# Rotary step of the q and k heads in batches of four, with the crossed halves on ScalarE, and fewer weight tiles in the second state input

## The diff under test

The rotary step takes four heads at once. ScalarE writes the crossed halves of four heads, one with its sign turned, into a buffer (`swap_halves`), and VectorE then needs three wide operations (`rotate`): times sine, times cosine, sum. The first batch stands ahead of `skip(0)`, the third after the fifth copy of the second state input on ScalarE. The second state input carries four weight tiles a group and not six, so that it holds blocks 50 and 51; block 52 follows it, and the attention holds 24 units, from block 53 on, and not 22. The attention's operations on VectorE start two scan steps later, after the second step of the scan and not ahead of the first.

```diff
 def attend_units(u):
-    return (22 * u + 9) // 18
+    return (24 * u + 9) // 18
...
-s5_in(1, 50, 6)
+s5_in(1, 50, 4)
 pe.wait_ge(bu_copied, 64)
...
-w_in_blocks(53, 1)
+w_in_blocks(52, 1)
...
-    w_in_unit(54 + j // 2, j % 2)
+    w_in_unit(53 + j // 2, j % 2)
...
+def swap_halves(b):                       # ScalarE
+    act.wait_ge(qnormed, 4 * b + 4)
+    if b:
+        act.wait_ge(qroped, 4 * b)
+    heads = proj[:, K + 4 * b:K + 4 * b + 4, :]
+    af(acc[0:HD // 2], heads[HD // 2:HD], ACT.Copy, scale=-1.0)
+    af(acc[HD // 2:HD], heads[0:HD // 2], ACT.Copy).then_inc(qswapped, 1)
...
 def bu(half):
     for v in range(2 * HALF):
...
-        if half == 1 and v in (9, 13, 17):
-            highs_to(103 + v // 4 - 2)
+        if half == 1 and v in (9, 17, 25):
+            highs_to(103 + v // 8 - 1)
+        if half == 1 and v == 5:
+            swap_halves(2)
...
 highs_to(100)
+swap_halves(0)
 evac_gates(49, 1)
 highs_to(101)
+swap_halves(1)
 act.wait_ge(y_ready, 4)
 highs_to(102)
 bu(1)
...
 act.wait_ge(units, 106)
 coefficients(1)
-evac_gates(50, 4)
+evac_gates(50, 3)
...
-evac_gates(54 + j // 2, 1)
+evac_gates(53 + j // 2, 1)
...
+def rotate(b):                            # VectorE
+    tiles = proj[:, K + 4 * b:K + 4 * b + 4, :]
+    dve.wait_ge(qswapped, b + 1)
+    turned = tmp[:].rearrange("p (k t) -> p k t", t=T)
+    st.mark(tt(turned, turned, sinq.unsqueeze(1).to_broadcast([P, 4, T]), ALU.mult))
+    st.link(tt(tiles, tiles, cosq.unsqueeze(1).to_broadcast([P, 4, T]), ALU.mult))
+    tt(tiles, tiles, turned, ALU.add).then_inc(qroped, 4)
 lows_to(100)
+dve.wait_ge(qnormed, NHK)
+rotate(0)
 skip(0)
 lows_to(101)
-dve.wait_ge(qnormed, NHK)
-for t in range(12):
-    tile, buf = proj[:, K + t, :], th[:, t % 2, :]
-    if t >= 2:
-        dve.wait_ge(qroped, t - 1)
-    st.mark(stt(buf[0:HD // 2], tile[HD // 2:HD], -1.0, sinq[HD // 2:HD], ALU.mult, ALU.mult))
-    st.link(tt(buf[HD // 2:HD], tile[0:HD // 2], sinq[0:HD // 2], ALU.mult))
-    st.link(tt(tile, tile, cosq, ALU.mult))
-    tt(tile, tile, buf, ALU.add).then_inc(qroped, 1)
-    if t % 2:
-        lows_to(min(102 + t // 2, 105))
+rotate(1)
+lows_to(102)
+rotate(2)
+lows_to(105)
...
 def attend(n):                            # called with n = 0, 1, ... 34 between the scan's steps
-    u = n // 2
-    if n % 2 or u > 2 * NH:
+    u = n // 2 - 1
+    if n % 2 or u < 0 or u > 2 * NH:
         return
```

More of the change, by code:

```diff
@@ L420, in build @@
         one_hot_made, qinv_ready, qinv_spread = sem("one_hot_made"), sem("qinv_ready"), sem("qinv_spread")
-        qroped = sem("qroped")
+        qroped, qswapped = sem("qroped"), sem("qswapped")
         x_gained, x_gained_act = sem("x_gained"), sem("x_gained_by_act")
```

## The computation

```python
def rope(x, pos):                      # rotary step, heads of 128
    ...
    x1, x2 = xf[..., :half], xf[..., half:]
    return jnp.concatenate([x1 * cos - x2 * sin, x2 * cos + x1 * sin], axis=-1)

def trunk_layer(...):
    proj = rmsnorm(x, norm_mix) @ w_in
    u, q, k, v, qi, ki, wi, gl = jnp.split(proj, ...)
    q = rope(rmsnorm(q.reshape(nb, s, N_HEADS, HEAD_DIM), q_norm), pos)      # 8 heads
    k = rope(rmsnorm(k.reshape(nb, s, N_KV_HEADS, HEAD_DIM), k_norm), pos)   # 4 heads
    ...
    y_att = attend(q, k, v, qi, ki, wi, pos)
    y_ssm, h_re, h_im = s5_scan(u, h0_re, h0_im, ...)   # h = a * h + b @ u, y = c @ h + d * u
    ...
    merged = gates[:, :, 0] * (y_ssm @ w_branch[0]) + gates[:, :, 1] * (y_att @ w_branch[1])
    x = x + merged @ w_out
    ...
```

## Where the time went without the edit

| | |
|---|---|
| time, median of 3 runs | 3014.46 us (3014.34 to 3015.56) |
| span of the profiled execution | 3013.6 us |
| TensorE busy | 2976.0 us, 99% |
| VectorE busy | 1966.5 us, 65% |
| ScalarE busy | 1249.4 us, 41% |
| TensorE clock granted | 9 of 9 tenths in all 40 slices |
| TensorE waits, whole span: L912 (transpose of the probabilities) for L1275 | 6.1 us, 10 times |
| TensorE waits: L790 (state input) for L1679 (`skip`) | 1.2 us, 2 times |
| TensorE waits: L807 (`s5_out`) for L1285 | 0.7 us, 2 times |

### Profiler output for the unedited kernel

The page is one execution under the profiler, slowest core; times in us unless marked ns, Lnnn a source line. Parts: engine busy times, 40 slices in busy tenths (PEclk is TensorE's granted clock), DMA queues, the critical chain, the costliest instruction groups (busy, mean ns, idle before and its releaser), DMA issues. The chain is left out here.

```text
span 3013.6 us, 58619 instructions
## 1 busy us (share of the span) xinstructions
PE 2976.0 (99%) x23480; PEld 2851.8 (95%) x23480; DVE 1966.5 (65%) x3145; ACT 1249.4 (41%) x1763; POOL 253.7 (8%) x239
## 2 busy tenths in 40 slices
PE   8999999999999999999999999999999999999999
PEld 7988888999999999999999888889999999999999
DVE  7669788577665545555576697985776565455653
ACT  4443334543544333434344433344444543333332
POOL 4420001300000000000034200013000000000000
PEclk9999999999999999999999999999999999999999
DMA  7557444755655655556555573446555556455564
GB/s 263 170 156 200 138 143 162 235 169 174 201 181 182 202 167 180 182 183 206 185 203 172 159 200 122 155 165 221 181 182 191 184 182 202 163 183 183 181 207 137
DMA packets 150623, 546.45 MB, mean 181 GB/s; under 512 B 19872, under 2 KB 25632, under 8 KB 149952
## 3 DMA queue, kind: packets, MB, share of 16 engines
q1 hardware_dynamic: 137728, 507.40, 50.6%
q0 software_dynamic: 12096, 35.67, 4.7%
q10 hardware_dynamic: 640, 1.16, 0.1%
HBM read 536.95 MB, written 7.21 MB: 181 GB/s over the span
## 5 line engine op out<-in xcount | busy, mean ns | idle before, releaser
L1840 DVE TENSOR_TENSOR w_ffn_low<-ring_ffn,w_ffn_high 128x1024 fp32r<-128x1024 f32 (+1 forms) x480 | 638.6, 1331 | 457.1 <-ACT w_ffn_high L1344 457.1
L1344 ACT ACTIVATE w_ffn_high<-ring_ffn 128x1024 fp32r<-128x1024 f32 (+1 forms) x480 | 548.0, 1142 | 641.8 <-PE main L1053 638.9
L1051 PE MATMUL main<-x_ffn_high,w_ffn_high 128*128 128x264 f32 x2816 | 791.7, 281 | 0.0
L1052 PE MATMUL main<-x_ffn_low,w_ffn_high 128*128 128x264 f32 x2816 | 791.3, 281 | 0.0
L1053 PE MATMUL main<-x_ffn_high,w_ffn_low 128*128 128x264 f32 x2816 | 791.3, 281 | 0.0
L1051 PEld LDWEIGHTS main<-x_ffn_high,w_ffn_high 128*128 128x128 f32 x2816 | 526.6, 187 | 0.1
L1052 PEld LDWEIGHTS main<-x_ffn_low,w_ffn_high 128*128 128x128 f32 x2816 | 526.6, 187 | 0.1
L1053 PEld LDWEIGHTS main<-x_ffn_high,w_ffn_low 128*128 128x128 f32 x2816 | 526.6, 187 | 0.0
L1051 PE MATMUL main<-hidden_high,w_ffn_high 128*128 128x264 f32 x1408 | 395.6, 281 | 0.0
L1052 PE MATMUL main<-hidden_low,w_ffn_high 128*128 128x264 f32 x1408 | 395.6, 281 | 0.0
L1053 PE MATMUL main<-hidden_high,w_ffn_low 128*128 128x264 f32 x1408 | 395.6, 281 | 0.0
(11 more groups left out here) (375 smaller groups left out, 4819.1 us busy)
## 6 DMA issues: line engine op xcount, KB each, us to landing
ring_ffn<-in_w_up SPq DMA_DIRECT2D x352, 512.0 KB, 3.3
ring<-in_w_in SPq DMA_DIRECT2D x260, 512.0 KB, 3.9
ring_ffn<-in_w_down SPq DMA_DIRECT2D x128, 704.0 KB, 4.1
ring<-in_w_br SPq DMA_DIRECT2D x64, 512.0 KB, 3.2
ring<-in_w_out SPq DMA_DIRECT2D x64, 512.0 KB, 3.3
w_low<-in_w_in POOLq DMA_DIRECT2D x20, 512.0 KB, 6.9
ring<-in_w_glu SPq DMA_DIRECT2D x16, 512.0 KB, 3.9
out_x<-x SPq DMA_DIRECT2D x7, 528.0 KB, 5.9
```

The source lines that it names most:

```text
L1051: mm(out, wfh[:, slot, w], high[:, kk, :], start=kk == 0, stop=False)
L1052: mm(out, wfh[:, slot, w], low[:, kk, :], start=False, stop=False)
L1344: af(wfh[:, s, 0:cols], ring_ffn[:, s, 0:cols], ACT.Copy).then_inc(high_ready, 1)
L1840: tt(wfl[:, s, 0:cols], ring_ffn[:, s, 0:cols], wfh[:, s, 0:cols].bitcast(F32), ALU.subtract).then_inc(low_ready, 1)
```

## Timing with the edit

New time over old: 1.0067, so slower.

The changed kernel takes 3035.11 us (median of 4 runs, 3034.62 to 3036.84) against 3014.87 us before: ratio 1.0067, 95% interval 1.0055 to 1.008. It is 20.2 us slower. The profiled execution's span is 3035.0 us, before 3013.6.

What follows compares the result with a forecast made beforehand. TensorE was taken as the bound, busy 99% of the span. Coefficients 3.5 us late, plus 1.3 in the attention, less about 1.8 back, gave 3 us a layer, 6 in all: 3020 us, range 3010 to 3025.

Steps and rivals of the forecast that it cites:

- What bounds the kernel: Whole kernel: TensorE, busy 99% of the span, is the bound; its work is the same, only its idle time can change.
- The stall in the state input: Second state input: TensorE's third group stalls 3 us, later groups up to 1 more; coefficients start 3.5 us late.
- The attention: Attention: the two-step later start costs 1.3 us more, about 1.8 us comes back at the last transpose.
- a gain of 0.5 us a layer: Attention: 1.3 us more from the later start, set against about 1.8 us back at the last transpose.
- The other side: State input and attention: no stall, scan no later, added units cover waits, 3006.5 us; faster by over 0.2% given 0.15.
- the direction, slower: Whole kernel: slower by over 0.2%, chance 0.45.

## Review

### Why the prediction was wrong

**Main cause.** The change opens two holes in TensorE's work in each layer, and around each its granted clock falls to half. The first: ScalarE's third swap of head halves sits inside the second state input, waits there 0.85 us for a rotation on VectorE, takes 2.2 us itself, and holds back two copies that TensorE's third group needs (2.80 us idle, 4.2 us in that input with the smaller waits). With only that swap and its rotation moved behind the input the kernel took 3027.7 us in place of 3035.1. The second: the attention's first head comes two scan steps later on VectorE, while TensorE has three weight units to do between unit 105, which the scan waits for, and the attention's first transpose, and not four as before; it idles 4.0 us. With that delay alone undone the kernel took 3023.5 us. With only the moved units and the delay, and no batched rotation, it took 3026.8, with the same idle 4.0 us; each of those two alone cost 0.6 and 1.9 us. Of the 21.4 us between the two spans, 8 to 9 are lost to the clock and the rest is idle time of TensorE, 12.4 us of it in these waits.

**What bounds the kernel.** Said: TensorE, so that only its idle time can change, as its work is the same. Half right: TensorE is the bound, but the work is the same only at the same clock. The clock was left out of the sum altogether, and it is 8 to 9 of the 21 us. The clock row of the kernel before reads 1.00 throughout, with waits of at most 1.2 us in these stretches. Its trace had one hint, at the very start: behind the wait of 7.5 us for the first weights the first matmul took 0.81 us and the next ones started 0.44 us apart, and later ones of the same line took 0.39 and started 0.22 apart. The clock row reads 1.00 there too, so the cause of that is not shown. The Trainium skill, "TensorE: Matmul & The Clock Gate", section "Part 1: The HAM clock gate (the "warmup" mystery)", says that the array's clock is halved when it has been idle and restored by work, 1.2 GHz and 2.4 GHz; the trace agrees: 0.50 or 1.00 in the narrow windows, other values only where it changed within one, and the starts of two matmuls in a row 0.22 us apart against 0.12.

**The stall in the state input.** Said: the second rotation ends at 384.3, the copies at 387.1, a stall of 3 us and up to 1 more. Right: 384.0, 386.96 and 2.80, and 4.2 us in all. Its consequence was priced too low: the input ended at 403.67 and not 401.8, as the third group and the start of the fourth ran mostly at the low clock, and the coefficients came 5.3 us late and not 3.5.

**The attention.** Said: beginning two steps later costs 1.3 us net, two more units fill TensorE's waits, VectorE's chain still ends last, and 1.8 us comes back at the last transpose. This is the step that failed. The sum had a gain of 0.5 us a layer here; with the later start alone undone the changed kernel was 11.8 us faster, 5.9 a layer. VectorE's last reciprocal came 7.5 us late (509.02 less 501.54), no longer the end of the chain: TensorE took the transpose that waits for it at 513.4, over 4 us after it, because it was itself behind. It had idled 4.04 us ahead of the first transpose and run the next unit in 6.15 us in place of 3.73. From 439.0 to 518.4 us TensorE was busy 78.71 of 79.4 us. The sum had looked at the pace of the loop and at its last head, and never asked how much work TensorE had left ahead of the first. Before, from the end of unit 105 (403.7) to the first transpose (420.3) TensorE had four units of 3.6 us and the small work. After the change it has three, from 410.4 on, done at 422.7, while the first probabilities must come through the coefficients and five scan steps, not three: the transpose could start at 426.8. The traces read as if each of the two edits alone lived on one and the same slack, the 4.18 us that VectorE used to wait for the first logits: the later head fills it, and the shorter row of units takes the logits forward. In neither of the kernels with one of the edits alone did VectorE wait ahead of its first head (413.12 and 410.45), so with both edits the slack is needed twice.

**The other side.** Said: with no stall the filled waits would give 3006.5 us. With the moved units alone the kernel took 3015.7 us: the waits ahead of the transposes fell from 6.1 to 3.6 us, but groups of four tiles are so short that ScalarE's copies with a high part among them make TensorE wait, 3.5 us more over both layers. The likeliest time of 3020 us and the range up to 3025 were too low; the direction, slower, had been given 0.45.

### What to carry to other kernels

Where a loop on another engine feeds TensorE, check its first pass by itself: what work stands on TensorE between its last common point with that loop and the first result it needs, and how long the other engines take over the same stretch. Moving filling work behind the first need, or starting the feeder later, may be free alone and dear together. And price a hole on a fully busy TensorE with the slow clock that may follow: here 12.4 us more of waits came with 8 to 9 us lost to the clock.

Work that relieves one engine should not be put on another between two steps that TensorE waits for, above all if it must wait there itself for the first engine; here an idle stretch of ScalarE shortly behind had room for it.

### What the runs showed of the hardware

Holes of 2.80 and 2.81 us (third group) and of 4.0 to 4.1 us (first transpose) were each followed by a granted clock of 0.50, in both layers. The clock was still 1.00 during most of each hole. In the first layer it fell about 0.9 us after TensorE had resumed (first hole) and 1.3 us before (second), as the shares of the windows above and of 424.0 to 426.8 (0.77) give. In the second layer it fell about 0.4 and 0.5 us before (0.67 in 1896 to 1898, work again from 1897.06; 0.91 in 1936 to 1938, work again from 1938.15). So most of the slow time falls on useful matmuls. Waits of up to 1.2 us left it at 1.00. The hole of 1.65 us (1.64 in the second layer), in the kernel with the batched rotation alone, was followed by the low clock in the first layer and not in the second:

```profile
380.00:404.00 24.00, 22.35 (x182) 18.98 (x180) 12.12 (x11) 14.13 (x34) 0.00 (x0) 0.93 0.28 90
...
1890.00:1914.00 24.00, 24.00 (x186) 20.63 (x182) 7.59 (x9) 13.93 (x40) 0.00 (x0) 1.00 0.35 118
```

TensorE's busy time rose from 2976.0 to 2984.1 us while the kernel did the same matmuls in more time: a matmul at the low clock is busy for longer (0.42 us against 0.28 in the state input). The Trainium skill, "Trainium Kernel Development and Optimization", section "Performance Expectations", warns that matmul busy time says little of how close a kernel is to its limit; the trace agrees: the busy time rose by 8.1 us while the kernel lost 20.

A copy on ScalarE of 64 partitions by 1056 elements took 1.08 to 1.09 us and of 128 by 1024 from 1.04 to 1.06: half the partitions saved nothing, so one swap of four heads, in two such copies, cost 2.2 us.
